# Decoder block: first loads whole on one queue, seven warm-up matmuls instead of fourteen

## The diff under test

All four pieces are loaded whole, 128 partitions each, by SyncE; ScalarE issues only `cols`. The semaphores of pieces 0 and 1 are waited for at 16 instead of 32. The warm-up on TensorE has 7 matmuls instead of 14.

```diff
-WARM_UP = 14
+WARM_UP = 7
...
-                eng.wait_ge(piece_loaded[q], 32 if q < 2 else 16)
+                eng.wait_ge(piece_loaded[q], 16)
...
-        def piece(eng, q, a, b, landed):
-            first, last = q * PIECE, (q + 1) * PIECE
-            eng.dma_start(staged[a:b, first:last], start[q, a:b, :]).then_inc(landed, 16)
+        def piece(eng, q, landed):
+            eng.dma_start(staged[:, q * PIECE:(q + 1) * PIECE], start[q, :, :]).then_inc(landed, 16)
...
-            piece(sp, 0, 0, P // 2, piece_loaded[0])
-            piece(sp, 1, 0, P // 2, piece_loaded[1])
-            piece(sp, 2, 0, P, piece_loaded[2])
-            piece(sp, 3, 0, P, w_loaded[0])
+            for q in range(4):
+                piece(sp, q, w_loaded[0] if q == 3 else piece_loaded[q])
...
             act.dma_start(cols[:, :], col_rows).then_inc(cols_loaded, 16)
-            piece(act, 0, P // 2, P, piece_loaded[0])
-            piece(act, 1, P // 2, P, piece_loaded[1])
```

## The program it belongs to

```python
def reference(x, norm1_g, w_in, b_gate, w_ret_o, w_moba_o, w_out, norm2_g, w_up, w_down, normf_g):
    for layer in range(DEPTH):                       # DEPTH = 1
        h = rms_norm(x, norm1_g[layer])
        z = h @ w_in[layer]                          # 1024 x 8704
        rq, rk, rv, rg, mq, mk, mv, gr, gm = jnp.split(z, SPLIT_IDX, axis=-1)
        ret = retention(to_heads(rq, RET_HEADS), to_heads(rk, RET_HEADS), to_heads(rv, RET_HEADS))
        ret = from_heads(group_rms(ret)) * jax.nn.silu(rg)
        y_ret = ret @ w_ret_o[layer]
        mo = moba_attention(to_heads(mq, MOBA_HEADS), to_heads(mk, MOBA_HEADS), to_heads(mv, MOBA_HEADS))
        y_moba = from_heads(mo) @ w_moba_o[layer]
        ...
        x = x + merged @ w_out[layer]
        h2 = rms_norm(x, norm2_g[layer])
        x = x + jnp.square(jax.nn.relu(h2 @ w_up[layer])) @ w_down[layer]
    return rms_norm(x, normf_g)
```

## Baseline

| | before |
|---|---|
| time, median of 3 runs | 415.69 us (415.64 to 415.70) |
| profiled execution, its own time | 415.06 us |
| its span in the trace | 413.2 us |
| TensorE matmul busy | 404.9 us (98% of the span) |
| VectorE, ScalarE busy | 269.7 us, 207.9 us |
| chain that ended last | PE 95%, DMA 1%, issue 1%, DVE 1% |
| mean granted clock of TensorE | 0.996 |

### One profiled run, no edit

One profiled execution on the slowest core, in us unless ns is written; L12 is line 12 of the kernel. 1 busy time (PEld: TensorE's weight loads), 2 busy tenths in 40 slices (PEclk: granted clock), 3 DMA queues, 4 the chain that ended last, 5 costly groups with the idle time before them and its releaser, 6 DMA issues.

```text
span 413.2 us, 5440 instructions
## 1 busy us (share of the span) xinstructions
PE 404.9 (98%) x2126; PEld 345.2 (84%) x2126; DVE 269.7 (65%) x281; ACT 207.9 (50%) x262; POOL 45.1 (11%) x32
## 2 busy tenths in 40 slices
PE   8999999999999999999999999999999999999993
PEld 7888888887888888888888888888888888888882
DVE  3858765555878878557588588665556666655515
ACT  4876455433664755594454374444444334444414
POOL 0000780000023324200240000000000000000001
PEclk9999999999999999999999999999999999999998
DMA  8998845565524433836227358565555556550002
GB/s 236 419 411 335 297 148 200 189 219 187 187 103 148 157 102 115 339 121 212 82 102 305 103 203 306 203 205 203 182 180 174 186 192 203 203 203 0 0 0 102
DMA packets 12257, 77.07 MB, mean 187 GB/s; under 512 B 1488, under 2 KB 1744, under 8 KB 3792
## 3 DMA queue, kind: packets, MB, share of 16 engines
q1 hardware_dynamic: 11936, 76.29, 52.2%
q10 hardware_dynamic: 304, 0.54, 0.6%
HBM read 75.78 MB, written 1.05 MB: 186 GB/s over the span
## 4 chain that ended last, share of the span: by engine, by line
PE 95%; DMA 1%; issue 1%; DVE 1%; ACT 0%; ACTq 0%; POOLq 0%; POOL 0%; DVEq 0%
PE pair L993 31%; PE pair L1025 19%; PE pair L996 16%; PE heads L1218 11%; PE work L1218 5%; PE retv L1218 5%; PE pair L1054 2%; DMA staged<-start_dram 1%; PE pair L1059 1%; PE heads L1086 1%; PE work L1105 1%; PE heads L1094 1%; PE work L1112 0%; PE retv L1131 0%; PE retv L1121 0%
## 5 line engine op out<-in xcount | busy, mean ns | idle before, releaser
L630 DVE TENSOR_TENSOR w_lo<-w_raw,w_hi 128x2048 fp32r<-128x2048 f32 x65 | 154.5, 2380 | 47.5 <-ACT w_hi L392 47.5
L392 ACT CAST w_hi<-w_raw 128x2048 fp32r<-128x2048 f32 x65 | 123.8, 1911 | 25.0 <-PE pair L1025 22.1
L993 PE MATMUL pair<-act_b,w_hi 128*128 128x512 f32 x320 | 80.5, 392 | 0.0
L1025 PE MATMUL pair<-w_hi,act_a 128*128 128x512 f32 x224 | 69.9, 390 | 0.0
L993 PEld LDWEIGHTS pair<-act_b,w_hi 128*128 128x128 f32 x320 | 58.1, 188 | 10.8
L993 PE MATMUL pair<-act_a,w_hi 128*128 128x512 f32 x208 | 53.8, 400 | 0.0
L1025 PEld LDWEIGHTS pair<-w_hi,act_a 128*128 128x128 f32 x224 | 42.1, 188 | 8.8
L996 PEld LDWEIGHTS pair<-act_b,w_lo 128*128 128x128 f32 x320 | 44.2, 190 | 3.5
L996 PE MATMUL pair<-act_b,w_lo 128*128 128x256 f32 x320 | 45.2, 282 | 0.0
L993 PEld LDWEIGHTS pair<-act_a,w_hi 128*128 128x128 f32 x208 | 37.7, 188 | 8.2 <-issue 1.2
L1025 PE MATMUL pair<-w_lo,act_a 128*128 128x512 f32 x112 | 43.6, 389 | 0.0
(11 more groups left out here) (123 smaller groups left out, 446.6 us busy)
## 6 DMA issues: line engine op xcount, KB each, us to landing
w_raw<-weights_dram SPq DMA_DIRECT2D x66, 1024.0 KB, 4.8
nat_b<-x_dram SPq DMA_DIRECT2D x2, 1024.0 KB, 11.1
staged<-start_dram SPq DMA_DIRECT2D x2, 512.0 KB, 7.2
w_raw<-weights_dram SPq DMA_DIRECT2D x2, 512.0 KB, 8.7
out_dram<-nat_b SPq DMA_DIRECT2D x4, 256.0 KB, 2.2
staged<-start_dram SPq DMA_DIRECT2D x2, 256.0 KB, 4.4
staged<-start_dram ACTq DMA_DIRECT2D x2, 256.0 KB, 5.2
decay<-consts_dram SPq DMA_DIRECT2D x1, 512.0 KB, 11.9
```

Source lines behind the costliest of these rows:

```text
L392: nc.scalar.copy(w_hi[:, slot, :], w_raw[:, slot, :]).then_inc(hi_made, 1)
L630: nc.vector.tensor_tensor(w_lo[:, slot, :], w_raw[:, slot, :], w_hi[:, slot, :].bitcast(F32), ALU.subtract).then_inc(lo_made, 1)
L993: nc.tensor.matmul(into[:, :], view_hi[:, k, col:col + P], moving[:, k, :, :], start=(k == 0), stop=False)
L1025: ins = nc.tensor.matmul(pair[parity][:, t, :], moving[:, 4 * half + k, part, t * P:(t + 1) * P], w[:, k, :], start=(half == 0 and k == 0 ...
```

## Forecast, written ahead of the run

The prediction took the end of unit 0 on TensorE as the bound: 1.3 us from sooner loads, cancelled within some tenths by a lower clock after the short warm-up, giving 415.7 us, range 414.3 to 417.0 us.

## Measured

New time over old: 0.9962, so close to no change.

The changed kernel takes 414.11 us (median of 6 runs, 413.87 to 414.25), the kernel before 415.78 us beside it (415.64 to 415.93): a ratio of 0.9962, 95% interval 0.9952 to 0.9973. It is faster by 1.67 us; forecast was no change, 415.7 us, with a lower bound of 414.3 us.

A forecast was written before the change was run, and what follows sets the result against it.

The forecast's parts named there:

- What bounds the head: TensorE at the start: past its first stall only it releases itself, so the time is set by when unit 0 gets through.
- The second piece before: Unit 0, kernel before: its second half waits for VectorE until 9.97 us; the piece ends on TensorE at 11.19 us.
- sum of zero: Unit 0: sooner loads and the lower clock cancel within some tenths, 415.7 us; chance 0.40 for within 0.2%.
- The landings: First two whole pieces: at 235 GB/s, 2.2 us a piece, there at about 4.3 and 6.4 us.
- the loads by themselves: Second piece on TensorE, everything else as it is: ends some 1.3 us sooner, near 9.9 us.
- The clock: TensorE after seven warm-up matmuls: unit 0 starts near 5.4 us at the lower level; pieces 0 and 1 end at 11.0 us.
- 6 us of work: TensorE's clock: the rise from 1.2 GHz is paid for by about 6 us of work, so it comes at 11.4 us.

## Afterwards

### Why the prediction was wrong

The main cause of the 1.67 us is the form of the first loads, those of unit 0 (the first 1 MB of weights) and x^T, which come together in four pieces. Pieces 0 and 1 as halves to 64 partitions came in at 231 to 236 GB/s (over 2 to 7 us), whether on one queue or on two; whole transfers to 128 partitions came in at 347 to 379 GB/s over the same time. With everything else as in the changed kernel and only these two pieces cut into halves of 64 partitions again, the kernel took 415.91 us instead of 414.11 us. With the loads made whole and the 14 warm-up matmuls kept, it took 413.53 us against 415.68 us: 2.15 us for the loads alone. Cut in two by columns, so that each half reaches 128 partitions, the loads brought 0.9 us (414.82 against 415.73 us); the rest went with uncut transfers and rows of 4 KB, which no run takes apart. The seven warm-up matmuls take 0.5 to 0.6 us back (414.11 us), and on the old loads they brought nothing (415.95 us).

- What bounds the head: the forecast said that TensorE runs without a foreign wait once unit 0 is through, so that only the end of unit 0 counts. Right: from there to the end it was 401.05 us before and 401.06 us after, and in none of the eight traces did TensorE wait for another engine behind unit 0; what differed was some 0.3 us at the very end, where the last stores run.
- The second piece before: the forecast took its end on TensorE, 11.2 us, from the one trace, whose own time was 415.06 us, but set its sum of zero against the median of 415.69 us. This term was mis-sized. In another execution of the same program, with a time (415.76 us) like the median of 415.68 us, the second piece was there at 8.48 us instead of 7.78 us and ended at 11.88 us. That is 0.7 us of gain that the forecast could not contain. The profile had a sign of it: the profiled execution took 415.06 us, 0.6 us less than the lowest of the plain runs (415.64 us).
- The landings: the forecast gave the whole pieces the rate of the halves, 235 GB/s, and named only the order as the gain: 4.3 and 6.4 us. They were there at 4.1 and 5.35 us, at 348 GB/s (2 to 4 us). The mechanism was missed, and its price with it: the forecast put the loads by themselves at 1.3 us, measured were 2.15 us (0.7 us of the difference is the early second piece of the point above). With the low clock the second piece would have been in time either way: ready 2.2 us after its landing, at 8.6 us, for TensorE, which came to its second half at about 9.2 us. The forecast had no term for the later pieces. By an estimate from its own 2.2 us a piece the fourth would have landed at 10.8 us and been ready at 13.0 us, 0.9 us after TensorE in fact came to its second half (11.68 + 0.46 = 12.1 us); so the faster rate may have counted there, which no run isolates.
- The clock: the forecast said that after the seven warm-up matmuls unit 0 starts at the lower level, 1.2 GHz, near 5.4 us, and that this level lasts about 6 us more, through pieces 0 and 1, which would end at 11.0 us. Right as to the start (5.32 us, four low-part matmuls in 1.05 us instead of 0.63 us). Wrong as to the length, and this is the step that failed: the level was low only until about 9.5 us, and the second piece ended at 10.28 us. By the forecast unit 0 would have ended at 11.2 + 2.8 = 14.0 us; it was 13.08 us. The "6 us of work" was read from one trace, in which the warm-up happened to be low throughout. In other executions the clock came up between 4.0 and 4.5 us (whole pieces, 14 warm-up matmuls) and between 5.0 and 5.5 us (a second trace of the kernel before), and with 7 warm-up matmuls it was up by 5.4 us in one trace (whole pieces on two queues). What sets the moment was not found.

Together: 0.9 us from the clock and 0.7 us from the baseline make the 1.6 us by which a sum of zero was off. Both sizes rest on one trace each.

The Trainium skill bears on the main cause in two places. The Trainium skill, "SBUF — State Buffer", section "Door 1: The DMA port swizzle (why `[64,N]` ≈ `[32,N]`)", says that partitions 0 to 63 reach only 8 of the 16 ports that transfers write through, and puts the limit at about 218 GB/s against 436 for all. The traces agree in the main: 347 to 379 GB/s lie below 436, while 231 to 236 GB/s, with both halves in flight, lie 6 to 8% above the 218. The Trainium skill, "DMA: Bandwidth & Descriptors", section "Rules for kernel authors", says of two transfers to disjoint halves not to bother, as both use the same 16 engines, and to use one transfer to 128 partitions. The traces agree here too: the half to partitions 0 to 63 on one queue and the half to 64 to 127 on the other together ran at 232 GB/s. No run here shows the ports themselves.

On the clock, the Trainium skill, "TensorE: Matmul & The Clock Gate", section "The HAM clock gate (the "warmup" mystery)", says that the moment of the rise varies between runs of the same kernel. The two traces of the kernel before agree: about 7 us in one, between 5.0 and 5.5 us in the other.

### What to carry to other kernels

Load whole, over 128 partitions, whatever the first matmul waits for, in the order of its use and on one queue: two halves over 64 partitions on two queues look parallel and ran here at two thirds of the rate, and sending the second whole piece over the other queue cost 0.7 us (414.81 against 414.11 us). Compare the time of the profiled execution with the spread of the plain runs before using its times as a baseline: here it lay 0.6 us outside, as much as a third of the effect. And, as far as this kernel shows, keep the warm-up of TensorE running until the data is there: with the faster loads 14 matmuls ended at 413.53 us, 7 at 414.11 us.

### What the runs showed of the hardware

- The column of the granted clock reads 1.00 in every window of the head, also where TensorE runs at half pace. The level is to be read from the length of like matmuls: four of 256 columns in 1.05 or 0.63 us, a warm-up instruction every 0.22 us (28 in 6.21 us) or, in the last part of the 14 on whole pieces, six in half a microsecond instead of four. The windows of the weight loads (the tile of ones brought into TensorE, once per instruction) of that kernel (window, busy time and count, granted clock, DMA share, GB/s):

```profile
3.00:3.50 0.50, 0.50 (x4) 1.00 0.97 358
4.50:5.00 0.50, 0.50 (x6) 1.00 0.53 197
```

- With a short warm-up the time mostly swings more from run to run: 415.44 to 418.09 us with halves and seven, 414.27 to 416.75 us with whole pieces on two queues and seven. The changed kernel itself stayed within 413.87 to 414.25 us over 6 runs. Yet the halves by columns swung as well, 414.52 to 415.73 us, with 14, and the kernel before, within 415.37 to 415.98 us over 26 runs, had 417.48 us once in 19 later ones; so neither the warm-up nor the clock was shown to be the source.
- On one queue the pieces do not land by their bytes: with whole pieces and 14 warm-up matmuls some 1.8 MB had been moved by 7 us, but the third piece, which ends at 1.6 MB, was there only at 7.7 us. What held it was not looked into.
